# The delta rule's preparation moved beside the end of S5, and the attention bias added on VectorE

## The diff under test

SiLU of q, k, v and the squares go to the start of ScalarE's part of S5. The column sums take the place of a modulation slab at the end of S5. The gates' arithmetic, the roots and the diagonals stand around the gated projection. The norms' rows are made on TensorE before the gate is read, in other PSUM banks. The slabs of the modulation that stood from the end of S5 on move back: four between the steps of the preparation, four into levels 1 to 4 of the inversion. In attention the product with the identity goes, and VectorE adds the bias to all scores.

```diff
@@ s5_pe
                 last.then_inc(S("s5_y"), 1)
-            ada_pe(pe, ADA_FIRST + 8)
+            pe.wait_ge(S("qk_sq"), 2)
+            column_sums(pe, psum[:, 2, 0:16], sq, S("head_sums"))
 
             pe.wait_ge(S("glu_lo"), 2)
...
             last.then_inc(slab_used[GD], 1)
-            ada_pe(pe, ADA_FIRST + 9)
@@ s5_dve
-            ada_dve(dve, done, ADA_FIRST + 8)
+            dve.wait_ge(S("gates_raw"), 1)
+            a_v = psum[:, 7, 0:16].rearrange("p (t e) -> p e t", t=NT)
+            heads_v = [ap.rearrange("p (h t) -> p h t", h=HEADS) for ap in (g_s, bg_s)]
+            done(dve.tensor_tensor(heads_v[0], a_v[:, 0:4, :], col("dt_bias", 0, TH).rearrange("p (h t) -> p h t", h=HEADS), ALU.add))
+            done(dve.tensor_copy(heads_v[1], a_v[:, 4:8, :]))
+            done(dve.tensor_scalar(e_s, g_s, -1.0, None, ALU.mult))
+            done(dve.tensor_scalar(sp_s, g_s, 0.0, None, ALU.max))
+            dve.tensor_tensor(e_s, e_s, g_s, ALU.max).then_inc(S("gate_in"), 1)
             for q in range(2):
                 dve.wait_ge(S("glu_hi"), q + 1)
...
+            dve.wait_ge(S("head_root"), 1)
+            done(dve.reciprocal(qk_r, qk_r))
+            diagonals(dve, qk_diag, qk_r, S("head_diag"))
+            dve.wait_ge(S("gdn_act"), GDN_ACT["gate_exp"][2])
+            done(dve.tensor_scalar(bg_s, bg_s, 1.0, None, ALU.add))
+            done(dve.reciprocal(beta_s, bg_s))
+            dve.wait_ge(S("gdn_act"), GDN_ACT["gate_ln"][0])
+            done(dve.tensor_tensor(sp_s, sp_s, e_s, ALU.add))
+            done(dve.scalar_tensor_tensor(g_s, sp_s, -1.0, ea_s, ALU.mult, ALU.mult))
+            dve.tensor_copy(th_view(g_b), bc(g_s, P)).then_inc(S("g_rows"), 1)
+            dve.tensor_copy(th_view(beta_b), bc(beta_s, P)).then_inc(S("g_rows"), 1)
...
-            ada_dve(dve, done, ADA_FIRST + 9)
@@ s5_act
+            for i in range(3):
+                act.wait_ge(S("convolved"), 2 * i + 2)
+                act.activation(qkv[i], qkv[i], ACT.Silu).then_inc(S("qkv"), 1)
+            for i in range(2):
+                act.wait_ge(S("qkv"), i + 1)
+                act.activation(sq[:, i * 1024:(i + 1) * 1024], area(3 + i, 1024), ACT.Square).then_inc(S("qk_sq"), 1)
             for q in range(2):
...
+            act.wait_ge(S("head_sums"), 1)
+            act.activation(qk_r, psum[:, 2, 0:16], ACT.Sqrt, bias=eps_col).then_inc(S("head_root"), 1)
+            act.wait_ge(S("gate_in"), 1)
+            act.activation(e_s, e_s, ACT.Exp, scale=-1.0).then_inc(S("gdn_act"), 1)
+            act.activation(bg_s, bg_s, ACT.Exp, scale=-1.0).then_inc(S("gdn_act"), 1)
+            act.activation(ea_s, col("a_log", 0, TH), ACT.Exp).then_inc(S("gdn_act"), 1)
+            act.wait_ge(S("gdn_act"), GDN_ACT["gate_exp"][0])
+            act.activation(e_s, e_s, ACT.Ln, bias=one_col).then_inc(S("gdn_act"), 1)
+            act.activation(warm, warm, ACT.Sigmoid)
@@ gdn_pe
-            pe.wait_ge(S("qk_sq"), 2)
-
-            pe.wait_ge(S("glu_gate"), CS5)
-            column_sums(pe, psum[:, 0, 0:16], sq, S("head_sums"))
-            ada_pe(pe, ADA_FIRST + 10)
-
+            rows_of(pe, 2, qk_diag, S("head_diag"), 0, S("head_rows"))
             pe.wait_ge(S("g_rows"), 2)
             pe.matmul(psum[:, 7, 32:32 + TH], upto, g_s, start=True, stop=True).then_inc(S("gdn_pe"), 1)
+            pe.wait_ge(S("glu_gate"), CS5)
             for e in range(TH):
...
-            ada_pe(pe, ADA_FIRST + 11)
-            rows_of(pe, 0, qk_diag, S("head_diag"), 0, S("head_rows"))
+            ada_pe(pe, ADA_FIRST + 8)
...
                         else:
                             last = pe.transpose(p_at, n3[:, e, :], ident)
                     last.then_inc(S("inv_p"), 1)
+                if lv in INV_ADA:
+                    ada_pe(pe, INV_ADA[lv])
@@ bias_pool
-                    pool.wait_ge(S("scores"), 2 * (bt - 1))
                     pool.wait_ge(S("nmax"), 2 * (bt - 1))
@@ att_pe, scores
-                    pe.matmul(psum[:, bank, 0:T], ident, bias, start=True, stop=False)
-                    pe.matmul(psum[:, bank, 0:T], q_a[rs, c, P:T], k_a[rs, c, :], start=False, stop=True)
+                    pe.matmul(psum[:, bank, 0:T], q_a[rs, c, P:T], k_a[rs, c, :], start=True, stop=True)
@@ att_dve, maxes
+                bias = bias_a[(4 * n + g // 2) % 2][:, 2 * (g % 2):2 * (g % 2) + 2, :]
...
                 dve.wait_ge(S("scores"), gt + 1)
-                done(dve.tensor_tensor(psum[:, b0:b0 + 2, T:SC], psum[:, b0:b0 + 2, T:SC], bias, ALU.add))
+                dve.tensor_tensor(psum[:, b0:b0 + 2, 0:T], psum[:, b0:b0 + 2, 0:T], bias, ALU.add)
+                done(dve.tensor_tensor(psum[:, b0:b0 + 2, T:SC], psum[:, b0:b0 + 2, T:SC], bias[:, :, P:T], ALU.add))
```

More of the change, by code:

```diff
@@ L1404, in build @@
         qkv = [q_t, k_t, v_t]
+        sq = arena[:, 12 * 1024:14 * 1024]
+        qk_r, o_r = tiny(16), tiny(8)
         PADT = T + CONV - 1
@@ L1606, in tok_view @@
             return ap.rearrange("p (c t) -> p c t", t=T)
-        sq, qk_diag = arena[:, 6 * 1024:8 * 1024], arena[:, 8 * 1024:10 * 1024]
-        qk_r, o_r = tiny(16), tiny(8)
+        qk_diag = arena[:, 8 * 1024:10 * 1024]
         g_b, beta_b, kb_t, eg = blk(10), blk(11), blk(12), blk(13)
@@ L1628, in half_blocks @@
             return v[:, :, odd, :]
+        INV_ADA = {1: ADA_FIRST + 12, 2: ADA_FIRST + 13, 3: ADA_FIRST + 14, 4: ADA_FIRST + 15}
         def gdn_pe(pe):
             upto = mat("upto")
-            pe.wait_ge(S("qk_sq"), 2)
-            pe.wait_ge(S("glu_gate"), CS5)
-            column_sums(pe, psum[:, 0, 0:16], sq, S("head_sums"))
-            ada_pe(pe, ADA_FIRST + 10)
+            rows_of(pe, 2, qk_diag, S("head_diag"), 0, S("head_rows"))
             pe.wait_ge(S("g_rows"), 2)
             pe.matmul(psum[:, 7, 32:32 + TH], upto, g_s, start=True, stop=True).then_inc(S("gdn_pe"), 1)
+            pe.wait_ge(S("glu_gate"), CS5)
             for e in range(TH):
-                last = pe.matmul(banks(4)[:, e * P:(e + 1) * P], th_view(g_b)[:, e, :], upto, start=True, stop=True)
+                last = pe.matmul(banks(0)[:, e * P:(e + 1) * P], th_view(g_b)[:, e, :], upto, start=True, stop=True)
             last.then_inc(S("gdn_pe"), 1)
-            ada_pe(pe, ADA_FIRST + 11)
-            rows_of(pe, 0, qk_diag, S("head_diag"), 0, S("head_rows"))
+            ada_pe(pe, ADA_FIRST + 8)
             pe.wait_ge(S("qk_normed"), 2)
             for e in range(TH):
-                last = pe.matmul(banks(0)[:, e * P:(e + 1) * P], th_view(beta_b)[:, e, :], ident, start=True, stop=True)
+                last = pe.matmul(banks(2)[:, e * P:(e + 1) * P], th_view(beta_b)[:, e, :], ident, start=True, stop=True)
             last.then_inc(S("gdn_pe"), 1)
-            ada_pe(pe, ADA_FIRST + 12)
+            ada_pe(pe, ADA_FIRST + 9)
             pe.wait_ge(S("kb"), 1)
             pe.wait_ge(S("diff"), 1)
+            pe.wait_ge(S("gdn_act"), GDN_ACT["eg"][0])
             kn, qn, kb = (tok_view(b) for b in (blk(4), blk(3), kb_t))
-            for bank, rhs in ((2, kb), (4, qn)):
+            for bank, rhs in ((4, kb), (0, qn)):
                 for e in range(TH):
@@ L1660, in gdn_pe @@
                 last.then_inc(S("gdn_pe"), 1)
-            ada_pe(pe, ADA_FIRST + 13)
             for e in range(TH):
-                last = pe.transpose(banks(0)[:, e * P:(e + 1) * P], blk(4)[:, e * P:(e + 1) * P], ident)
+                last = pe.transpose(banks(2)[:, e * P:(e + 1) * P], blk(4)[:, e * P:(e + 1) * P], ident)
             last.then_inc(S("gdn_pe"), 1)
-            ada_pe(pe, ADA_FIRST + 14)
+            ada_pe(pe, ADA_FIRST + 10)
             pe.wait_ge(S("n_qk"), 2)
             for e in range(TH):
-                last = pe.transpose(banks(2)[:, e * P:(e + 1) * P], scratch[:, 1024 + e * P:1024 + (e + 1) * P], ident)
+                last = pe.transpose(banks(4)[:, e * P:(e + 1) * P], scratch[:, 1024 + e * P:1024 + (e + 1) * P], ident)
             last.then_inc(S("gdn_pe"), 1)
-            ada_pe(pe, ADA_FIRST + 15)
+            ada_pe(pe, ADA_FIRST + 11)
             pe.wait_ge(S("nat_read"), 1)
@@ L1735, in gdn_act @@
         def gdn_act(act):
[L1736 to L1750, removed]
             act.wait_ge(S("gdn_pe"), GDN_PE["g_cum_rows"][0])
-            act.activation(eg, banks(4), ACT.Exp).then_inc(S("gdn_act"), 1)
+            act.activation(eg, banks(0), ACT.Exp).then_inc(S("gdn_act"), 1)
             act.wait_ge(S("gc"), 1)
@@ L1774, in gdn_dve @@
         def gdn_dve(dve, done):
[L1776 to L1789, removed]
@@ L1790, in gdn_dve @@
-            dve.tensor_copy(th_view(g_b), bc(g_s, P)).then_inc(S("g_rows"), 1)
-            dve.tensor_copy(th_view(beta_b), bc(beta_s, P)).then_inc(S("g_rows"), 1)
-            ada_dve(dve, done, ADA_FIRST + 10)
+            dve.wait_ge(S("head_rows"), 1)
+            dve.scalar_tensor_tensor(blk(3), blk(3), DK ** -0.5, banks(2), ALU.mult, ALU.mult).then_inc(S("qk_normed"), 1)
```

(40 more changed lines are left out.)

## The computation

```python
mod = c_act @ w_ada[l] + b_ada[l]                    # the modulation, 24 slabs of 256 columns
# hybrid mixer: S5 on 512 features, gated delta rule on 512 (4 heads of 128)
y = y_s5 + d_skip * u;  y = gelu(y);  y = y * sigmoid(y @ w_glu + b_glu)
...
qkv = silu(causal_depthwise_conv(qkv, conv_w))
q = l2norm(heads(q)) * (GDN_HEAD_DIM ** -0.5);  k = l2norm(heads(k));  v = heads(v)
beta = sigmoid(b_gate)
g = -exp(a_log) * softplus(a_gate + dt_bias)
...
g = cumsum(g);  decay = exp(where(causal, g[..., :, None] - g[..., None, :], -inf))
kkt = einsum('bhncd,bhnsd->bhncs', k_beta, k) * decay
sol = triangular_solve(where(strict, kkt, 0) + eye, rhs)   # then the chunks' recurrence
...
# attention of layers 0 and 3 (relative bias) and 2 (distance bias)
s = einsum('bhqd,bkhd->bhqk', qc, kb) * scale + bias
p = softmax(where(valid, s, NEG_INF));  o = einsum('bhqk,bkhd->bqhd', p, vb)
```

## The kernel as it stood

| | |
|---|---|
| time, median of 3 (lowest to highest) | 2805.86 us (2802.09 to 2806.77) |
| profiled execution: time, span | 2811.89 us, 2810.1 us |
| TensorE busy | 2710.2 us, 96% |
| VectorE busy | 1748.8 us, 62% |
| ScalarE busy | 1249.0 us, 44% |
| mean granted clock of TensorE | 0.98 |
| chain that ended last: TensorE, VectorE, ScalarE, DMA | 87%, 7%, 2%, 2% |

### Profiler output for the unedited kernel

The page is one execution under the profiler, slowest core; times in us unless marked ns, Lnnn a source line. Parts: engine busy times, 40 slices in busy tenths (PEclk is TensorE's granted clock), DMA queues, the critical chain, the costliest instruction groups (busy, mean ns, idle before and its releaser), DMA issues.

```text
span 2810.1 us, 36376 instructions
## 1 busy us (share of the span) xinstructions
PE 2710.2 (96%) x15082; PEld 2326.5 (83%) x15082; DVE 1748.8 (62%) x1957; ACT 1249.0 (44%) x1588; POOL 136.8 (5%) x227
## 2 busy tenths in 40 slices
PE   7988989999999999999999999999999999999998
PEld 6977878888878897888889888888978888897887
DVE  6883467767656637565666666666455666655665
ACT  3202246656444446444444444445454444445443
POOL 4000000000000001001000000000000010000000
PEclk9998989999999999999999999999999999999999
DMA  7431147878655454656544655654535556453652
GB/s 254 159 111 62 59 164 263 304 280 302 210 187 192 159 174 148 205 187 203 187 165 150 235 196 178 200 180 143 173 120 181 197 175 212 165 168 118 217 180 90
DMA packets 349489, 509.42 MB, mean 181 GB/s; under 512 B 14880, under 2 KB 295488, under 8 KB 349328
## 3 DMA queue, kind: packets, MB, share of 16 engines
q1 hardware_dynamic: 342960, 484.17, 51.2%
q0 software_dynamic: 5792, 20.78, 2.2%
q10 hardware_dynamic: 576, 2.20, 0.2%
HBM read 506.04 MB, written 1.05 MB: 180 GB/s over the span
## 4 chain that ended last, share of the span: by engine, by line
PE 87%; DVE 7%; ACT 2%; DMA 2%; issue 1%; POOL 0%; SPq 0%; DVEq 0%; POOLq 0%; ACTq 0%
PE psum L425 18%; PE psum L426 18%; PE psum L427 18%; PE psum L805 15%; PE psum L806 8%; PE psum L1237 2%; PE psum L2407 1%; PE psum L2406 1%; DVE raw_r L412 1%; PE psum L2419 1%; PE psum L2438 1%; PE psum L1598 1%; DMA arena<-in_w_up 0%; PE psum L819 0%; DMA wlo_f<-in_w_up 0%
## 5 line engine op out<-in xcount | busy, mean ns | idle before, releaser
L412 DVE TENSOR_TENSOR raw_r<-raw,whi 128x2048 fp32r<-128x2048 f32 x185 | 421.7, 2290 | 163.9 <-ACT whi L404 163.2
L404 ACT ACTIVATE whi<-raw 128x2048 fp32r<-128x2048 f32 x185 | 350.5, 1906 | 11.1 <-DMA raw<-in_w_up 8.5
L412 DVE TENSOR_TENSOR place_lo<-arena,place_hi 128x2048 fp32r<-128x2048 f32 x107 | 244.2, 2290 | 94.9 <-ACT place_hi L404 94.9
L806 PE MATMUL psum<-act_both,place_lo 128*128 128x256 f32 x944 | 264.1, 280 | 0.0
L893 ACT ACTIVATE scratch<-scratch 128x256 f32<-128x256 f32 x112 | 46.8, 418 | 462.7 <-DVE scratch L969 462.7
L805 PE MATMUL psum<-act_both,place_hi 128*128 128x512 f32 x704 | 247.9, 392 | 0.0
L805 PE MATMUL psum<-act_both,whi 128*128 128x512 f32 x640 | 228.5, 398 | 0.0
L404 ACT ACTIVATE place_hi<-arena 128x2048 fp32r<-128x2048 f32 x107 | 202.5, 1904 | 2.1 <-DMA arena<-in_ff_w_in 2.0
L425 PE MATMUL psum<-whi,act_both 128*128 128x256 f32 (+1 forms) x552 | 180.2, 326 | 5.4 <-DVE act_both L661 3.2
L806 PEld LDWEIGHTS psum<-act_both,place_lo 128*128 128x128 f32 x944 | 177.8, 188 | 2.4
L806 PE MATMUL psum<-act_both,raw_r 128*128 128x256 f32 x640 | 179.6, 281 | 0.0
(11 more groups left out here) (556 smaller groups left out, 6587.8 us busy)
## 6 DMA issues: line engine op xcount, KB each, us to landing
arena<-in_ff_w_in SPq DMA_DIRECT2D x182, 512.0 KB, 5.1
raw<-in_ff_w_in SPq DMA_DIRECT2D x126, 512.0 KB, 4.9
arena<-in_ff_w_out SPq DMA_DIRECT2D x88, 512.0 KB, 4.6
raw<-in_ff_w_out SPq DMA_DIRECT2D x68, 512.0 KB, 4.5
wlo_f<-in_ff_w_in SPq DMA_DIRECT2D x44, 512.0 KB, 4.9
raw<-in_w_ada SPq DMA_DIRECT2D x20, 1024.0 KB, 5.2
raw<-in_w_gate SPq DMA_DIRECT2D x35, 512.0 KB, 4.2
raw<-in_w_up SPq DMA_DIRECT2D x35, 512.0 KB, 5.9
```

The source lines that it names most:

```text
L404: act.activation(hi, loaded, ACT.Copy).then_inc(S("slab_hi"), 1)
L412: dve.tensor_tensor(lo, loaded, hi.bitcast(F32), ALU.subtract).then_inc(S("slab_lo"), 1)
L806: last = pe.matmul(both[:, 0, :], lo[:, c, g, cs], act_hi[:, k, :], start=False, stop=k == KD - 1)
```

## Timing with the edit

The edit saved 1.1% of the run time.

| | before | after |
|---|---|---|
| time, median (lowest to highest), 4 executions each | 2806.32 us (2802.09 to 2810.37) | 2772.87 us (2770.31 to 2775.88) |
| profiled execution: time, span | 2811.89, 2810.1 us | 2775.88, 2774.1 us |
| TensorE, VectorE, ScalarE busy | 2710.2, 1748.8, 1249.0 us | 2662.5, 1760.8, 1247.4 us |

The ratio is 0.9885, 95% interval 0.9867 to 0.9903: the change makes the kernel 32 us faster (27 to 37). The forecast was 2789 us, 2779 to 2801.

A forecast was written before the change was run, and what follows sets the result against it. Around the end of S5 the prediction took TensorE's waits and clock as the limit, in attention's later turns VectorE. From 2805.9 us, minus 20 for the mixer, plus 3 for attention, it forecast 2789 us, range 2779 to 2801.

The forecast's parts named there:

- 20 us for the mixer: Around the end of S5 and the delta rule's start: TensorE's waits and lower clock mostly come back, gain about 20 us.
- a loss of 3 us in attention: Three attention layers: VectorE's additions and TensorE's lost bias products nearly cancel, a loss of 1 us a layer.
- The mixer's total: From 200 to 260 us: 24.9 us of TensorE idle time and lower clock, of which some 5 us stay.
- slabs of the modulation placed in the inversion only move: Inversion: TensorE is the limit there, so the four slabs placed in it only move; no separate size given.
- VectorE as the limit of the later turns: Attention's later turns: VectorE has about 1.4 us of room, additions want 2.4, so turns lose about 0.3 us each.
- the size of what TensorE saves: Attention: bias products take 10.6 us busy a layer; only the first two turns truly save, up to 2.6 us.

## Afterwards

### Why the prediction missed the range: attention gained where a loss was forecast

**Main cause.** The kernel went from 2806.3 to 2772.9 us. About 10 us come from the three attention layers, where the score products of two heads run at the same time once no bias product stands between them: with the attention part alone the kernel was 9.5 us faster (ratio 0.9966, 0.9956 to 0.9977). The other 23 or so come from the hybrid mixer, where TensorE waits far less and its clock is higher. The forecast, 2789 us, had 20 us for the mixer and a loss of 3 us in attention, so attention makes up 13 of the 16 us that it missed.

**The mixer's total held, its parts less so.** The step said that 24.9 us of TensorE's idle time and lower clock lie around the end of S5, in 200 to 260 us, and that 5 us of them stay. Idle time there fell from 12.5 to 1.4 us and the clock's cost from 12.4 to 6.8, so 8.2 us stayed. What made up for it had not been counted: before, TensorE idled 1.6 us and ran at a granted clock of 0.91 in 260 to 280 us, and idled 1.0 us from there to the inversion's end; after, it idled 0.04 us from 260 us to that end, at full clock; and S5 itself ended 1.9 us earlier. The inversion ends 22.9 us earlier in this pair of traces, 20.8 against the mean of three traces with the old mixer. ScalarE's SiLU and squares were part of it: with these alone moved beside S5 the kernel was 7 us faster (5 to 10). The gates' arithmetic and the norms' rows were not run alone, so their share is what is left.

**That slabs of the modulation placed in the inversion only move held.** With the four slabs put ahead of the inversion, its end moved by 0.7 us. The whole kernel's ratio to before, 0.9912 (0.989 to 0.9934) against 0.9885 (0.9867 to 0.9903), leaves more room; it is not resolved.

**VectorE as the limit of the later turns held.** The step said that its new addition of 0.69 us a turn makes the later turns longer by 0.3 us each. In layer 0 VectorE is busy 17.35 of 17.76 us of these turns. With its 24 additions left out, so that the second half of the queries gets no bias, the three layers were 11.7 us shorter in the traces (7 us by the ratios, whose intervals overlap). In layer 0 the stretch from the third turn's addition to the seventh turn's normalisation grew from 24.45 to 26.73 us, by 2.3 us, where 0.3 us a turn makes about 2. Layers 2 and 3 were not taken apart like this.

**The step that failed is the size of what TensorE saves.** It said that the bias products cost what their rows show, 10.6 us in a layer, 0.6 us a head, and that only the first two turns save, up to 2.6 us a layer. Measured, the four heads of the first two turns fell from 5.9 to 1.7 us, 1.05 us a head, and the third turn's scores, which the forecast left out, from 3.0 to 1.0 us; VectorE could start on the third turn of layer 0 6.1 us earlier. The forecast's sum had a slip besides: six later turns at 0.3 us against a saving of up to 2.6 us do not make a loss of 1 us a layer, but a gain of up to 0.8; that is up to 5 us of the miss, and the size of the saving is the rest. The busy time of a product is not what it costs its neighbours. The score products of an even head sit on rows 0 to 63 of the array and those of an odd head on rows 64 to 127. With nothing between them they run at the same time: two heads take 0.86 us where one took 0.85 behind its bias. A product on all 128 rows between them ended that, and the 64-row weights were loaded only when it was nearly through: the weight load idled 0.33 us behind a product of 256 columns, 0.02 us behind one of 8. Two runs show that this counts for more than the columns do. With all bias products kept but put ahead of both heads, a turn's scores fell from 2.95 to 2.0 us and the kernel was 9.5 us faster (ratio 0.9966, 0.9957 to 0.9976). With the bias products gone but a product of 8 columns on all rows ahead of each head, a head took 1.16 us, so 0.74 of the 1.06 us that it had saved were lost again; the columns are the other 0.32. That kernel fell back to 2808.0 us, ratio to before 1.0024 (1.0009 to 1.0039), most of it, by an estimate from the granted clocks (0.970 against 0.981), because TensorE's clock was lower.

The Trainium skill, "TensorEngine Tiling (Array Packing)", section "Key Properties", has both rules: tiles of the array load weights and multiply in parallel, and a change of the tiling mode drains TensorE. The traces agree with both: rows of x4 where the heads stand together, and a 64-row weight load that waits for the 128-row product ahead of it, 15.9 us in 48 changes from 128 to 64 rows before, 8.0 in 24 with the new order.

**What the forecast did not have: a lower clock in attention without the bias products.** In layer 0 after the change TensorE was busy 11.57 of 17.76 us, and its granted clock was 0.81 in that stretch and 0.53 in the 8.5 us behind it. Over 60 us from the layer's first scores the granted clock was 0.97 in the three kernels that keep the bias products, 0.83 in three where VectorE adds the bias, also in the one that has only the attention part of the change, and 0.89 without both; so the lower clock comes with that part. Why it falls is open: with the products of 8 columns added TensorE was busy 55 of 60 us and the clock was 0.74. The last turns, from VectorE's last normalisation but one to the last output product, took 7.6 us where they had taken 5.3, and TensorE's pieces of the chain, 5.8 us instead of 3.5, account for all of that. With it and 2.3 us on VectorE, and 0.6 us behind the last output product, where the clock is still low, layer 0 kept 0.9 us of its 6.1. Layers 2 and 3 kept more, 7.0 and 2.6 us (7.0 and 0.8 with the attention part alone); 1.4 to 1.6 of layer 2's lie behind attention, in column sums at a higher clock, and showed as well where attention was unchanged.

### What to carry to other kernels

Price a product on TensorE from start to start of the products around it, and look at its rows of the array: one 128-row product between 64-row products on different halves cost their overlap as well. Even one of 8 columns cost 0.74 us a head here, 0.42 of them the overlap. Before moving it to another engine, try the order that keeps products of one shape together; here this gave the same 9.5 us without loading VectorE, which had only 1.4 us of room in 15, and left the granted clock of layer 0 at 0.97. Put work of an idle ScalarE and filler products of TensorE where the chain waits, and read the granted clock of the stretch as part of its price.

### What the runs showed of the hardware that was not expected

- Products on the two halves of the rows ran fully beside each other in f32: two heads 0.86 us, one head 0.85 us behind its bias.
- A 128-row product of 8 columns between them took 0.32 us from its start to the next, against 0.63 us for one of 256 columns: with so few columns, half of that remained, and the loss of the overlap in full.
- With TensorE's part of attention shorter, its granted clock was lower: 1.00 before, 0.84 after in the matching 15 us of layer 0; and with the 8-column products 0.50 to 0.51 for 30 us, though TensorE was busy 26.1 of them.
- Put ahead of both heads, the bias products did not bring the lower clock: 0.97 over 60 us of layer 0, as before, against 0.83 without them.
